# Sampled tokens' attention on 128 rows with padded queries, a replicated bias table, and prompt attention by query tile

**Profile.** How to read it: one execution, slowest core, us unless ns; L and a number is a source line. 1 busy time by engine, 2 the same in 40 slices (tenths; PEclk the granted TensorE clock), 3 DMA queues, 4 the chain that set the end, 5 groups by cost and what they waited for, 6 DMA issues and landing times.

```text
span 3164.6 us, 53808 instructions
## 1 busy us (share of the span) xinstructions
PE 2952.0 (93%) x22105; PEld 2859.0 (90%) x22105; DVE 1298.7 (41%) x2032; ACT 781.6 (25%) x1151; POOL 197.9 (6%) x367
## 2 busy tenths in 40 slices
PE   7999999979886885679999999999999999999999
PEld 6999999969875664479999999999999999999999
DVE  5345322244423533332354532454334544345442
ACT  4122232321343421232322222222212221122221
POOL 3000000001220000001110000000000000000000
...
GB/s 211 87 102 87 78 82 85 76 132 1 104 107 53 1 1 53 27 85 107 99 90 89 86 79 99 87 86 85 82 99 87 86 85 78 100 86 90 85 78 130
DMA packets 104660, 265.99 MB, mean 84 GB/s; under 512 B 12754, under 2 KB 41970, under 8 KB 103074
## 3 DMA queue, kind: packets, MB, share of 16 engines
...
q0 software_dynamic: 144, 1.11, 0.1%
...
## 4 chain that ended last, share of the span: by engine, by line
PE 71%; DVE 5%; ACT 2%; issue 1%; POOL 0%; DMA 0%; ACTq 0%; DVEq 0%; POOLq 0%
PE ps L572 70%; PE ps L576 1%; DVE x_lo L1946 0%; DVE arena L1852 0%; DVE arena L1850 0%; DVE arena L1885 0%; DVE arena L1881 0%; DVE arena L1880 0%; DVE arena L1883 0%; DVE arena L1905 0%; DVE w_lo L1521 0%; ACT arena L1384 0%; ACT arena L1422 0%; DVE x_whole L1512 0%; DVE x_lo L1516 0%
## 5 line engine op out<-in xcount | busy, mean ns | idle before, releaser
L572 PE MATMUL ps<-x_hi,w_hi 128*128 128x256 f32 (+1 forms) x4896 | 1021.2, 290 | 37.0 <-DVE w_lo L1521 28.3
L1521 DVE TENSOR_TENSOR w_lo<-w_whole,w_hi 128x1024 fp32r<-128x1024 f32 (+1 forms) x450 | 512.7, 1141 | 1318.6 <-ACT w_hi L1120 1309.4
L572 PE MATMUL ps<-x_hi,w_lo 128*128 128x256 f32 (+1 forms) x4896 | 1016.0, 289 | 0.0
L572 PE MATMUL ps<-x_lo,w_hi 128*128 128x256 f32 (+1 forms) x4896 | 1013.8, 288 | 0.0
L1120 ACT ACTIVATE w_hi<-w_whole 128x1024 fp32r<-128x1024 f32 (+1 forms) x450 | 442.4, 984 | 1605.0 <-PE ps L572 1601.4
L572 PEld LDWEIGHTS ps<-x_hi,w_hi 128*128 128x128 f32 x4896 | 794.5, 189 | 43.7 <-DVE w_lo L1521 18.6
L572 PEld LDWEIGHTS ps<-x_lo,w_hi 128*128 128x128 f32 x4896 | 793.3, 190 | 0.0
L572 PEld LDWEIGHTS ps<-x_hi,w_lo 128*128 128x128 f32 x4896 | 788.0, 188 | 0.0
L572 PE MATMUL ps<-arena 128*128 128x128 f32 (+19 forms) x2408 | 456.0, 346 | 70.0 <-ACT arena L1104 8.7
L572 PEld LDWEIGHTS ps<-arena 128*128 128x128 f32 (+10 forms) x2408 | 368.2, 224 | 133.2 <-issue 37.9
L572 PE MATMUL ps<-act_lo,w_hi 128*128 128x256 f32 (+1 forms) x1408 | 290.2, 287 | 0.0
(11 more groups left out here) (203 smaller groups left out, 1406.3 us busy)
## 6 DMA issues: line engine op xcount, KB each, us to landing
...
arena<-in_cache_kt SPq DMA_DIRECT2D x48, 128.0 KB, 2.4
arena<-in_x_t SPq DMA_DIRECT2D x4, 1088.0 KB, 11.4
```

Of the source, the lines that this page charges most:

```text
L572: return e.matmul(out, lhsT, rhs, start=start, stop=stop, skip_group_check=True)
L1521: e.tensor_tensor(wlo[h % 2][:, 0:n], raw[h % SLOTS][:, 0:n], whi_f[h % 2][:, 0:n], ALU.subtract).then_inc(w_lo, 1)
```

**Timings so far.**

| | us |
|---|---|
| median of 3 runs | 3160.34 |
| the profiled execution's own time | 3166.49 |
| its span in the trace | 3164.6 |
| TensorE busy | 2952.0 (93%) |
| VectorE busy | 1298.7 (41%) |
| ScalarE busy | 781.6 (25%) |
| mean granted TensorE clock | 0.94 of full |

**Reference program.**

```python
def nsa_mixer(q, q_pos, rows, win_k, win_v, win_pos, gates, k_norm_g, cmp_pe, cmp_w1, cmp_w2, rel_bias):
    ...
    o_cmp, p_cmp = cmp_attend(q, q_pos, kc, vc, rel_bias)
    ...
        o_slc = slc_attend(q, q_pos, idx, kb, vb, rel_bias)
        o_win = win_attend_direct(q, q_pos, win_k, win_v, win_pos, rel_bias)
    o = (gates[:, :, 0, :, :, None] * o_cmp + gates[:, :, 1, :, :, None] * o_slc
         + gates[:, :, 2, :, :, None] * o_win)
```

**Patch.**

1. The bias table is stored in DRAM 128 times over (8 x 128 x 640). With that copy, a read whose partition step is 639 words gives row p the table shifted by p the right way round. Products with `flip` and their copies go. The sampled tokens' biases are read for 32 (head, token) rows and that four times, in 16 small reads instead of 4.
2. The sampled tokens' attention works on 128 rows: 4 sequences x 8 heads x 4 tokens. GpSimd puts the queries into zeroed 128-column blocks (`qs`), one block for each pair, which holds that pair's 16 queries at their columns and zero elsewhere; 8 products accumulated in one PSUM bank then give scores of 128 rows x 256 keys, and 8 more of 128 x 32 give all new keys (the foreign ones are masked by a large negative bias). A pass k (0 compressed, 1 to 4) is then one softmax on 128 rows with the gate multiplied into the scale; three turns; 16 value products of 16 columns and 2 of 64. All passes accumulate in PSUM bank 0, which is zeroed by one product with a zero tile. Scores are two passes ahead of the values.
3. Prompt attention takes tile 3 of all 8 heads first, then tile 2, 1 and 0; four heads' outputs of one tile share a bank and one copy (`heads_out`).
4. SyncE loads keys and values separately; the reload of `mix[:, 0:4]` (`ya_in`) now comes after them, since `qs` lies in its place.
5. In the DeltaNet tail VectorE makes a `w_lo` before the state update instead of behind it, and ScalarE splits piece 3t+5 before the rstd instead of behind it.

```diff
-        table_dram = nc.dram_tensor("bias_table", (QH, TAB), F32, kind="Internal").ap()
+        table_dram = nc.dram_tensor("bias_table", (QH, P, TAB), F32, kind="Internal").ap()
...
-        ATT = [(h, i) for h in range(QH) for i in range(4)]
+        ATT = [(h, i) for i in (3, 2, 1, 0) for h in range(QH)]
...
-            e.dma_start(flip, A["flip"]).then_inc(w2_in, 16)
+            e.dma_start(late, A["consts"][:, NCONST:NCONST + NLATE]).then_inc(late_in, 16)
-            e.wait_ge(ya_out, 16)
-            e.dma_start(mix[:, 0:4], ya_dram).then_inc(ya_in, 16)
...
+            e.wait_ge(c_pe, 3)
+            for p in range(2):
+                sample_keys(p)
+                sample_values(p)
+            for p in range(2, 4):
+                e.wait_ge(y_s, p)
+                sample_keys(p)
+                e.wait_ge(y_v, p)
+                sample_values(p)
+            e.wait_ge(y_s, 5)
+            e.wait_ge(ya_out, 16)
+            e.dma_start(mix[:, 0:4], ya_dram).then_inc(ya_in, 16)
+
...
-            e.wait_ge(bf_in, 16)
-            for h in range(QH):
-                last = mm(bank(h), flip[:, 0:P], bfull[:, h])
-            last.then_inc(turned_pe, 1)
-            e.wait_ge(turned, 1)
-            e.wait_ge(bs_in, 16 * REP)
-            for g in range(G):
-                last = mm(bank(g, KEYS, 16), flip[0:16, P:P + 16], biasS[:, g])
-            last.then_inc(turned_pe, 1)
...
-                y = bank(h % 2, P, P, P * i)
-                if i == 0 and h >= 2:
-                    e.wait_ge(a_ye, h - 1)
+                y = bank(s // 4 % 2, P, P, P * (s % 4))
+                if s % 4 == 0 and s >= 8:
+                    e.wait_ge(a_ye, s // 4 - 1)
...
+            def sample_scores(k):
+                if k == 0:
+                    for bh in range(2):
+                        for q in range(8):
+                            c = G * NCP + NCS * (8 * bh + q)
+                            last = mm(bank(6, NCS, P, 16 * bh), qs[:, bh, q], kcT[:, c:c + NCS], q == 0, q == 7)
+                else:
+                    kind, bh = (k - 1) // 2, (k - 1) % 2
+                    e.wait_ge(k_in[bh], 16 * 8 * (kind + 1))
+                    if kind:
+                        e.wait_ge(y_m, k - 1)
+                    for q in range(8):
+                        mm(bank(4 + bh, PAST), qs[:, bh, q], kbuf[bh][:, q // G, q % G], q == 0, q == 7)
+                    for q in range(8):
+                        last = mm(bank(4 + bh, NS, P, PAST), qs[:, bh, q], kvq[:, 4 + 4 * kind + q % G, TP:NT], q == 0, q == 7)
+                last.then_inc(y_s, 1)
+
+            def sample_turn(k):
+                e.wait_ge(y_p, k + 1)
+                if k >= 2:
+                    e.wait_ge(y_c_, k - 1)
...
+                    x = s_S[(k - 1) % 2]
+                    for j in range(2):
+                        tr(bank(b, P, P, P * j), x[:, P * j:P * j + P])
+                    last = tr(bank(b, P, NS, PAST), x[:, PAST:PAST + NS])
+                last.then_inc(y_t, 1)
+            def sample_values(k):
+                e.wait_ge(y_c_, k + 1)
+                if k == 0:
+                    mm(bank(0, 2 * P), ones, s_PT[1], True, False)
+                    for q in range(16):
+                        last = mm(bank(0, 16, P, 16 * q), vcS[:, q], s_PC[:, 16 * q:16 * q + 16], False, False)
+                else:
+                    kind, bh = (k - 1) // 2, (k - 1) % 2
+                    e.wait_ge(v_in[bh], 16 * 8 * (kind + 1))
+                    pt, pn = s_PT[bh], s_PN[bh].rearrange("p (b n) -> p b n", b=4)
+                    for q in range(8):
+                        for j in range(2):
+                            mm(bank(0, 16, P, P * bh + 16 * q), vbuf[bh][:, q // G, j, q % G], pt[:, P * j + 16 * q:P * j + 16 * q + 16], False, False)
+                    y = bank(0, P, P, P * bh).rearrange("p (b n) -> p b n", b=4)
+                    for g in range(G):
+                        last = mm(y[:, :, 16 * g:16 * g + 16], vnS[:, kind, g], pn[:, :, 16 * g:16 * g + 16], False, True)
+                last.then_inc(y_v, 1)
+
+            e.wait_ge(late_in, 16)
+            e.wait_ge(a_m, len(ATT))
+            for bh in range(2):
+                last = mm(bank(7, 24, P, 24 * bh), sel_t[0:NS, P * bh:P * bh + P], sm[0:NS, 4, 0:24])
+            last.then_inc(y_g, 1)
...
+            e.wait_ge(q_pad, 17)
+            sample_scores(0)
+            sample_scores(1)
+            e.wait_ge(a_pt, 2 * len(ATT))
+            sample_turn(0)
+            sample_scores(2)
             e.wait_ge(a_ye, QH)
...
-                e.wait_ge(kv_in[bh], 16 * 16 * (kind + 1))
-                for q in range(8):
-                    last = mm(bank(q, KEYS, 16), qs[:, 4 * bh + q // G, 16 * (q % G):16 * (q % G) + 16], kbuf[bh][:, q // G, q % G])
...
+            sample_values(0)
+            for k in range(1, 5):
+                sample_turn(k)
+                if k + 2 < 5:
+                    sample_scores(k + 2)
+                sample_values(k)
+
+            e.wait_ge(y_done, 1)
...
-            e.dma_start(table_dram, tabs).then_inc(t_out, 16)
+            e.dma_start(table_dram, tabs.unsqueeze(1).broadcast_to([QH, P, TAB])).then_inc(t_out, 16)
...
-            for r in range(REP):
-                src = bass.AP(table_dram.tensor, r * TAB + PAST - TS, [[1, TS], [REP * TAB, G], [1, KEYS]])
-                e.dma_start(biasS[TS * r:TS * r + TS], src).then_inc(bs_in, 16)
+            for t in range(TS):
+                for b in range(4):
+                    src = bass.AP(table_dram.tensor, PAST - 1 - t, [[P * TAB, QH], [1, KEYS]])
+                    e.dma_start(biasS[32 * b + t:32 * b + 32:TS], src).then_inc(bs_in, 16)
...
-                e.wait_ge(q_n, t + 1)
-                rstd(W["rs"], bank(2), 1.0 / P, eps1).then_inc(q_rs, 1)
                 if t == 1:
                     e.wait_ge(c_in[1], 16 * 17)
                 piece_split(3 * t + 5)
+                e.wait_ge(q_n, t + 1)
+                rstd(W["rs"], bank(2), 1.0 / P, eps1).then_inc(q_rs, 1)
...
-            src = bass.AP(table_dram.tensor, 0, [[1, P], [TAB, QH], [1, 512]])
+            src = bass.AP(table_dram.tensor, P - 1, [[TAB - 1, P], [P * TAB, QH], [1, 512]])
...
-            e.wait_ge(turned_pe, 1)
-            for h in range(QH):
-                last = e.activation(bfull[:, h], bank(h), ACT.Copy)
-            last.then_inc(turned, 1)
-            e.wait_ge(turned_pe, 2)
-            for g in range(G):
-                last = e.activation(biasS[:, g], bank(g, KEYS, 16), ACT.Copy)
-            last.then_inc(turned, 1)
+                e.activation(VN[:, b // 2, b % 2].rearrange("p j d -> p (j d)"), bank(b), ACT.Copy)
+            e.activation(vnS.rearrange("p k g d -> p (k g d)"), bank(4, 4 * P, NS), ACT.Copy).then_inc(v_act, 1)
...
+            def heads_out(c):
+                e.wait_ge(a_y, 4 * c + 4)
+                i, h = ATT[4 * c][1], 4 * (c % 2)
+                e.activation(mix[:, 4 + h:8 + h, P * i:P * i + P], bank(c % 2).rearrange("p (h t) -> p h t", h=4), ACT.Copy).then_inc(a_ye, 1)
...
+            def sample_exp(k):
+                e.wait_ge(y_m, k + 1)
+                if k == 0:
+                    e.activation(sC2, sC2, ACT.Exp).then_inc(y_e, 1)
+                else:
+                    x = s_S[(k - 1) % 2]
+                    e.activation(x, x, ACT.Exp, bias=mx[:, k:k + 1], accum_out=zz[:, k:k + 1]).then_inc(y_e, 1)
...
+                    e.activation(s_PT[(k - 1) % 2], bank(b, PAST), ACT.Copy)
+                    e.activation(s_PN[(k - 1) % 2], bank(b, P, NS, PAST), ACT.Copy).then_inc(y_c_, 1)
...
+                piece_split(3 * t + 3)
                 e.wait_ge(q_o, t + 1)
                 if t > 0:
                     e.wait_ge(q_s, t)
...
-                piece_split(3 * t + 3)
...
+            e.wait_ge(bf_in, 16)
...
+                    e.tensor_tensor(s_S[bh][:, 0:PAST], bank(4 + bh, PAST), biasS[:, 0:PAST], ALU.add)
+                    link(e.tensor_tensor(s_S[bh][:, PAST:PAST + NS], bank(4 + bh, NS, P, PAST), biasN[:, bh], ALU.add))
+                    e.tensor_reduce(mx[:, k:k + 1], s_S[bh], AX, ALU.max, negate=True).then_inc(y_m, 1)
...
+                    kind, bh = (k - 1) // 2, (k - 1) % 2
+                    link(e.reciprocal(rz[:, k:k + 1], zz[:, k:k + 1]))
+                    link(e.tensor_tensor(rz[:, k:k + 1], rz[:, k:k + 1], gr[:, bh, kind + 1:kind + 2], ALU.mult))
+                    e.tensor_scalar(s_S[bh], s_S[bh], rz[:, k:k + 1], None, ALU.mult).then_inc(y_p, 1)
+
+            sample_max(0)
+            for k in range(5):
+                if k + 1 < 5:
+                    sample_max(k + 1)
+                sample_scale(k)
...
-            def softmax(s, q, n, step):
...
+            e.memset(s_PT[1], 0.0)
+            e.memset(qs, 0.0).then_inc(q_pad, 1)
+            e.wait_ge(q_pad, 1)
+            e.wait_ge(q_in, 16)
+            for b in range(NB):
+                for g in range(G):
```

(3 more changed lines are left out.)

241 lines of the change are left out of this document (97 added, 144 removed).

**Effect.** Change in run time: -3.8%.

The changed kernel takes 3044.11 us (median of 4 runs, 3038.77 to 3049.73), the kernel before 3164.22 (4 runs, 3156.17 to 3172.33): a ratio of 0.9621, 95% interval 0.9588 to 0.9653, or 120 us less. Forecast were 3030, 3000 to 3062. The sum came out this close partly by luck: a loss that was not in it (22.6 us) and a gain that was sized too small (by 12.3 us) lie on either side.

The account below looks back on a forecast made before the run. About 500 us in the middle were taken as limited by TensorE's waits and low clock; projection, output projection and FFN stay. -81.6 + 2 - 31 - 14.5 - 5 = -130 us led to a forecast of 3030, range 3000 to 3062.

Parts of the forecast that it names:

- Sampled tokens: Sampled tokens' attention: from 168.6 us to 87, of which 15 are TensorE waits; -81.6.
- Half at each level: Sampled tokens' attention: TensorE work of 98 us at 1.2 GHz, 46 at 2.4, about half at each clock; stage 87.
- Rival 1: Sampled tokens' attention stays at 1.2 GHz: 26 us more, 3056; chance 0.14.
- Rival 2: Sampled tokens' attention runs at 2.4 GHz, as TensorE is kept busy: 26 us less, 3004; chance 0.12.
- Prompt attention: Prompt attention: equal steps in a row make TensorE the bound for tiles 3, 2, 1; 152.5 to 121 us, -31.
- Rival 3: Prompt attention keeps its step times, set by the VectorE and ScalarE loop; only the drain gains: 21 more, 3051; chance 0.09.
- Turning of the biases: Before the compressed scores: bias turning goes, -15.6, four turns and a copy are added, 1.1; -14.5.
- DeltaNet tail: DeltaNet tail: four `w_lo` waits, 9.4 us in all, go, but other late parts follow; -5, between -9.4 and +2.
- Bias table: Store grown from 20 KB to 2.6 MB, issued at 49.4 and waited for at 175, stays hidden: 0.
- Rival 4: Slow replicated store from 8 partitions holds ScalarE's queue at 175, splits behind it; at 8 GB/s 3233 us; chance 0.03.
- The 16 reads: ScalarE's queue: 16 x 0.34 = 5.4 us against 1.35, covered by 4.97 idle before each split; 0.
- Group norm: ScalarE's table load and squaring of two chunks now wait for the last copies first; +2.

Follow-up runs that it names:

- the tail undone: Changed kernel with both DeltaNet tail moves undone (VectorE's low part behind the state update, ScalarE's rstd ahead of the split): 3051.5 us, ratio 0.9645.
- the keys first: Changed kernel with the fourth pass's 8 key loads issued ahead of the third pass's 8 value loads in SyncE's queue: 3030.53 us, ratio 0.9574.
- The wide values: Changed kernel with the sampled tokens' 16-column value products made 128 columns wide; part of the compressed branch is missing from its output: 3031.32 us, ratio 0.9575.
- the copy from DRAM: Changed kernel with the table stored once, then replicated to 128 places from DRAM to DRAM, the 16 reads right behind: 3023.47 us, ratio 0.9552.
- the last version: Changed kernel with win_old behind the store's wait, fourth-pass keys earlier, 128-column values and small reads spread four by four: 2999.72 us, ratio 0.9473.

**Why the prediction was right, and where not.**

- **Sampled tokens, -81.6.** Right, and by its own working: TensorE busy 72.4 us of 85.1, where the mean of 98 and 46 gave 72; a late pass's values 8.05 where 8.7 was reckoned; waits of 9.6, 1.9 and 2 x 0.6 where 10, 2.2 and 2 x 0.9 stood. "Half at each level" was taken, not derived, and the profiles with the tail undone and with the keys first have 68.3 and 68.0 us busy in this stage, so that the 72 came out this exactly is luck. Rival 1, 98 us busy at the low clock throughout, falls. The wide values show that the clock in the earlier trace rows was read rightly: with 16 columns it stays low in a stretch without idle time, with 128 in the same place it is high. Rival 2, the Trainium skill's rule that activity releases the clock (TensorE: Matmul & The Clock Gate, Part 1), fails for the 16-column products, at 7.95 us busy of 8.00 and a granted clock of 0.50, and fits the last two passes with 128 columns, at 1.00. GpSimd's zeroing and copies did not run during prompt attention, as the prediction had it, but ahead of it, between the tail and the compressed scores, where they cost TensorE nothing:

```profile
942.82 2.23 POOL L2107 COPY arena<-arena 128x16 f32<-128x16 f32 x16 [1.44 <-DMA arena<-q_spill]
```

- **Prompt attention, -31.** Right: -27 in a profile with a fall of the clock, -32 in two without it (tail undone, keys first), 5.2 apart. Late steps of tiles 3, 2, 1 and 0 came 5.0, 4.0, 3.1 and 2.2 us apart (between ScalarE's exponentials, L1407), where 4.9, 3.8, 2.7 and 1.9 were forecast, so the small ones were priced 0.3 to 0.4 too low. Undoing the order makes the wait for copies 21.2 us again instead of 5.1. Rival 3 falls.
- **Turning of the biases, -14.5.** -14.7. The read of `bfull` was never waited for.
- **DeltaNet tail, -5, between -9.4 and +2.** The mechanism was right, the size outside its own bounds: -17.3. VectorE's move is worth 12.5 to 12.9 of it. The bound took the sum of one wait in the earlier trace rows as the most that could go; it left out that an earlier `w_lo` also relieves the chain behind it (`cmp_lo`, 1.9) and that the same instructions take 3.0 less busy time when the waits are gone, which the nine profiles with the moves and the two without them agree on. A further 4.4 are clock that the move did not make.
- **Bias table, 0.** The step that failed. "it is issued at 49.4 and waited for at 175, 125 us later": I looked for the first wait *for* the store and not for what is queued *behind* it on its own engine, though the very next instruction there is a DMA issue, and splits for TensorE stand behind that. Rival 4 named the transfer and the queue (8 partitions, ScalarE), but looked at the wait for the store at 175 and so put the point from which it decides at 10 GB/s, 255 us; at 49 GB/s the store costs 20.3 already, at the next issue. The Trainium skill's rule cited there (DMA: Bandwidth & Descriptors, on how many engines a DMA takes) agrees, with a DMA share of 0.44 to 0.47. But about half the engines did not give half of 200 GB/s, the 26 us of the prediction; at 49 GB/s it is 53 (an estimate from that rate).
- **The 16 reads, 0.** 0.73 us each, not 0.34; they make TensorE wait 2.2 to 2.4 us where they stand together (3.3 with the copy from DRAM ahead of them), and nothing where they are spread: TensorE is busy 60 of 60 us from 190 to 250 in the last version.
- **Group norm, +2.** +3.4, and as foreseen: ScalarE's table load came at 1311.29, ahead of the last value products, and comes at 1205.58 now, behind the last copies.
- **Sum.** -130 forecast, -117 between the profiles: +22.6 for the store's neighbour, -12.3 more in the tail, the rest within 4.
